# Three page buffers, with the low half of x written over x

### Which function is being tuned?

```python
z = rms_norm(h, norm_g) @ w_in                  # latent, rope key, retention k and v
ckv = rms_norm(ckv, kvnorm_g); kpe = rope(kpe, pos)
S = S * s_dec + einsum('bjhd,bjhe->bhde', kb * k_dec, vb)      # retention state
...
ckv_past = pool_ckv[page_table].reshape(DB, -1, KV_LORA)       # 16384 tokens x 256
kpe_past = pool_kpe[page_table].reshape(DB, -1, MLA_ROPE)      # 16384 tokens x 64
s_past = einsum('bqhc,bkc->bhqk', q_lat, ckv_past) + einsum('bqhr,bkr->bhqk', q_pe, kpe_past)
p = softmax(s * MLA_SCALE); out = einsum('bhqk,bkc->bqhc', p, ckv_past)
```

### What was edited?

- There is a third buffer for a step's latents, `nat2`. Step g + 3 is gathered once the values of step g are added. The rope keys keep two buffers, so a gather also waits for the transpose of the step two before.
- The room for it comes from `xl`, which is now placed over `xr`: the low half overwrites x. The load of x for block s therefore waits until the products of block s - 2 are finished (`pr_ok`), where it waited for that block's low half (`x_lo`).
- The gain on GpSimd and the high half on ScalarE move from p = 0 to p = 1, the low half on VectorE from p = 1 to p = 2. The sum of squares stays at p = 0.
- SyncE issues the store of the last latents ahead of the load of x.
- Before its first slot GpSimd gathers three steps, the third after the first transpose.

```diff
--- before.py
+++ after.py
@@ -66,6 +66,7 @@
 VW = KVL + 2
 SLOTS = 3 * OTHERS
 FIRST_SLOT = 2
+NATS = 3
 
 
 class Room:
@@ -769,9 +770,12 @@
 
     with ExitStack() as ctx:
         r = Room(nc, ctx, "pp")
-        xr = [r.sb(f"xr{j}", [P, KD, P]) for j in range(2)]
+        xr, xl = [], []
+        for j in range(2):
+            xr.append(r.sb(f"xr{j}", [P, KD, P]))
+            xl.append(nc.alloc_sbuf_tensor_at(f"pp_xl{j}", [P, KD, P], F32R, offset=nc.sbuf_base - 4 * D))
         xh = [r.sb(f"xh{j}", [P, KD, P], F32R) for j in range(2)]
-        xl = [r.sb(f"xl{j}", [P, KD, P], F32R) for j in range(2)]
+        nat2 = r.sb("nat2", [P, TPP, KVL])
         rows = r.sb("rows", [P, D])
         rot = [r.sb(f"rot{j}", [P, 3 * (HD // 2 + ROPE // 2)]) for j in range(2)]
         gain = r.sb("gain", [P, KD])
@@ -794,7 +798,7 @@
         pe_sin = r.sb("pe_sin", [P, ROPE])
         latent = [r.sb(f"latent{j}", [P, KVL]) for j in range(2)]
         pe2 = r.sb("pe2", [P, 2, ROPE])
-        nat, kp, turned = held.nat, held.kp, held.turned
+        nat, kp, turned = held.nat + [nat2], held.kp, held.turned
         none = r.sb("none", [P, TQ * QR])
         negated = r.sb("negated", [P, TQ * QR])
         probs = r.sb("probs", [P, TQ * QR])
@@ -813,7 +817,7 @@
         x_in = [r.sem(f"x_in{j}") for j in range(2)]
         rot_in = [r.sem(f"rot_in{j}") for j in range(2)]
         lat_out = [r.sem(f"lat_out{j}") for j in range(2)]
-        nat_in = [r.sem(f"nat_in{j}") for j in range(2)]
+        nat_in = [r.sem(f"nat_in{j}") for j in range(NATS)]
         HALF = HD // 2
         R64 = 3 * HALF
         CONSTS = 16 * 2
@@ -829,7 +833,7 @@
                 def load(s):
                     j = s % 2
                     if s >= 2:
-                        sp.wait_ge(x_lo, s - 1)
+                        sp.wait_ge(pr_ok, 3 * (s - 1))
                     sp.dma_start(xr[j][:, :, :], t["x_oth_t"][s]).then_inc(x_in[j], 16)
                     if s >= 1:
                         sp.wait_ge(sum_ok, s)
@@ -853,10 +857,10 @@
                 load(1)
                 load_rotation(1)
                 for s in range(OTHERS):
+                    if s >= 1:
+                        store(s - 1)
                     if s + 2 < OTHERS:
                         load(s + 2)
-                    if s >= 1:
-                        store(s - 1)
                     if s + 2 < OTHERS:
                         load_rotation(s + 2)
                     if s == 0:
@@ -870,11 +874,11 @@
 
             @block.gpsimd
             def _(pool):
+                def apply_gain(s):
+                    pool.wait_ge(x_in[s % 2], 16 * (s // 2 + 1))
+                    pool.tensor_tensor(xr[s % 2][:, :, :], xr[s % 2][:, :, :], gain[:, :].unsqueeze(2).to_broadcast([P, KD, P]), ALU.mult).then_inc(xg_ok, 1)
+
                 def prepare(s):
-
-                    if s:
-                        pool.wait_ge(x_in[s % 2], 16 * (s // 2 + 1))
-                        pool.tensor_tensor(xr[s % 2][:, :, :], xr[s % 2][:, :, :], gain[:, :].unsqueeze(2).to_broadcast([P, KD, P]), ALU.mult).then_inc(xg_ok, 1)
                     pool.wait_ge(sum_ok, s + 1)
                     pool.tensor_scalar(mean[:, s:s + 1], total[:, s:s + 1], 1.0 / D, EPS, ALU.mult, ALU.add).then_inc(mean_ok, 1)
                     pool.wait_ge(mean_ok, s + 1)
@@ -903,21 +907,32 @@
                 pool.wait_ge(const_in, CONSTS)
                 for g in range(2):
                     gather(pool, t, keep, g, nat[g], kp[g], nat_in[g])
+                pool.wait_ge(turn_ok, 1)
+                gather(pool, t, keep, 2, nat[2], kp[0], nat_in[2])
                 for n in range(SLOTS):
                     s, p = divmod(n, 3)
                     if p == 0 and s + 1 < OTHERS:
                         prepare(s + 1)
+                    if p == 1 and s + 1 < OTHERS:
+                        apply_gain(s + 1)
                     if p == 2:
                         weigh(s)
                     g = step_at(n - 2)
-                    if g is not None and g + 2 < STEPS:
+                    if g is not None and g + NATS < STEPS:
                         pool.wait_ge(pv_ps, g + 1)
-                        gather(pool, t, keep, g + 2, nat[g % 2], kp[g % 2], nat_in[g % 2])
+                        pool.wait_ge(turn_ok, g + 2)
+                        gather(pool, t, keep, g + NATS, nat[g % NATS], kp[(g + NATS) % 2], nat_in[g % NATS])
                     if p == 0:
                         latent_root(s)
 
             @block.scalar
             def _(act):
+                def add_squares(s):
+                    act.wait_ge(rows_in, 16 * (s + 1))
+                    if s >= 1:
+                        act.wait_ge(sum_ok, s)
+                    act.activation(squares[:, :], rows[:, :], ACT.Square, accum_out=total[:, s:s + 1]).then_inc(sum_ok, 1)
+
                 def high(s):
                     j = s % 2
                     if s == 0:
@@ -925,11 +940,7 @@
                         act.wait_ge(x_in[0], 16)
                         for i in range(KD):
                             act.activation(xh[0][:, i, :], xr[0][:, i, :], ACT.Copy, scale=gain[:, i:i + 1]).then_inc(x_hi0, 1)
-                    act.wait_ge(rows_in, 16 * (s + 1))
-                    if s >= 1:
-                        act.wait_ge(sum_ok, s)
-                    act.activation(squares[:, :], rows[:, :], ACT.Square, accum_out=total[:, s:s + 1]).then_inc(sum_ok, 1)
-                    if s == 0:
+                        add_squares(0)
                         return
                     act.wait_ge(xg_ok, s)
                     if s >= 2:
@@ -980,6 +991,8 @@
                 for n in range(SLOTS + 3):
                     s, p = divmod(n, 3)
                     if p == 0 and s + 1 < OTHERS:
+                        add_squares(s + 1)
+                    if p == 1 and s + 1 < OTHERS:
                         high(s + 1)
                     if step_at(n) is not None:
                         exp(step_at(n))
@@ -1040,11 +1053,11 @@
                     dve.tensor_copy(pe2[:, 1, :], pe2[:, 0, :]).then_inc(norm_ok, 1)
 
                 def turn(g):
-                    dve.wait_ge(nat_in[g % 2], 32 * (g // 2 + 1))
+                    dve.wait_ge(nat_in[g % NATS], 32 * (g // NATS + 1))
                     if g >= 1:
                         dve.wait_ge(s_ps, g)
                     dve.transpose(turned[:, 0:KVL // QR, :, :].rearrange("p c x q -> p x c q"),
-                                  nat[g % 2][:, :, :].rearrange("p x (c q) -> p x c q", q=QR))
+                                  nat[g % NATS][:, :, :].rearrange("p x (c q) -> p x c q", q=QR))
                     dve.transpose(turned[:, KVL // QR:, :, :].rearrange("p c x q -> p x c q"),
                                   kp[g % 2][:, :, :].rearrange("p x (c q) -> p x c q", q=QR)).then_inc(turn_ok, 1)
 
@@ -1076,11 +1089,11 @@
                         turn(step_at(n + 1))
                     if step_at(n) is not None:
                         new_low(step_at(n))
-                    if p == 1 and s + 1 < OTHERS:
-                        low(s + 1)
                     if p == 1 and s < OTHERS:
                         norm_latents(s)
                         rotate_keys(s)
+                    if p == 2 and s + 1 < OTHERS:
+                        low(s + 1)
 
             @block.tensor
             def _(pe):
@@ -1141,7 +1154,7 @@
                     pe.wait_ge(p_ok, g + 1)
                     for x in range(TQ):
                         for j in range(QUADS):
-                            mm = pe.matmul(ps_o[j * QR:j * QR + ROWS_Q, :], p_turned[:, x, j, :], nat[g % 2][:, TQ * j + x, :],
+                            mm = pe.matmul(ps_o[j * QR:j * QR + ROWS_Q, :], p_turned[:, x, j, :], nat[g % NATS][:, TQ * j + x, :],
                                            start=(x == 0), stop=(x == TQ - 1))
                     mm.then_inc(pv_ps, 1)
 
```

### What does the profiler show before the change?

One profiled execution on the slowest core, in us unless ns is written; L12 is line 12 of the kernel. 1 busy time (PEld: TensorE's weight loads), 2 busy tenths in 40 slices (PEclk: granted clock), 3 DMA queues, 4 the chain that ended last, 5 costly groups with the idle time before them and its releaser, 6 DMA issues. The chain is left out here.

```text
span 720.0 us, 12472 instructions; the slowest of 8 cores (699.9 to 720.0 us)
## 1 busy us (share of the span) xinstructions
PE 622.9 (87%) x5042; PEld 520.7 (72%) x5042; DVE 337.5 (47%) x711; ACT 228.6 (32%) x485; POOL 178.2 (25%) x217
## 2 busy tenths in 40 slices
PE   4897998998479969979979889999599998968794
PEld 4897998998468757868768677888376867655572
DVE  3667445474163335434433453432473364331894
ACT  5243354333223221232213312231343334141441
POOL 1057100290232351253323312321140000000441
PEclk9999999999699998999999989999699999989797
DMA  8783458853664442362445424270590000000811
GB/s 220 235 266 91 124 168 234 252 161 125 199 189 147 148 156 80 135 220 70 124 177 148 148 83 140 75 240 10 149 354 1 1 0 1 1 1 15 279 72 59
DMA packets 35133, 95.38 MB, mean 132 GB/s; under 512 B 4930, under 2 KB 16898, under 8 KB 32516
## 3 DMA queue, kind: packets, MB, share of 16 engines
q1 hardware_dynamic: 31492, 73.61, 33.3%
q0 software_dynamic: 3584, 20.97, 8.6%
HBM read 84.38 MB, written 10.19 MB: 131 GB/s over the span
## 5 line engine op out<-in xcount | busy, mean ns | idle before, releaser
L157 PE MATMUL pp_ps<-kv_high,pp_xh 128*128 128x320 f32 (+1 forms) x336 | 128.5, 383 | 6.9 <-DVE pp_xl L1006 6.9
L158 PE MATMUL pp_ps<-kv_low,pp_xh 128*128 128x320 f32 (+1 forms) x336 | 124.5, 370 | 0.0
L159 PE MATMUL pp_ps<-kv_high,pp_xl 128*128 128x320 f32 (+1 forms) x336 | 124.3, 370 | 0.0
L1046 DVE STREAM_TRANSPOSE held_places<-held_places 128x2048 f32<-128x2048 f32 x16 | 36.9, 2308 | 97.3 <-DMA held_places<-cache_kpe,keep_index 97.3
L157 PEld LDWEIGHTS pp_ps<-kv_high,pp_xh 128*128 128x128 f32 x336 | 64.6, 192 | 17.4 <-DVE pp_xl L1006 7.2
L159 PEld LDWEIGHTS pp_ps<-kv_high,pp_xl 128*128 128x128 f32 x336 | 64.3, 191 | 10.3
L157 PE MATMUL op_ps<-op_xh,op_wh 128*128 128x258 f32 x192 | 59.3, 309 | 14.3 <-DVE op_xl L483 10.0
L158 PEld LDWEIGHTS pp_ps<-kv_low,pp_xh 128*128 128x128 f32 x336 | 64.6, 192 | 9.1
L477 DVE TENSOR_TENSOR op_wl<-op_raw,op_wh 128x1024 fp32r<-128x1024 f32 x32 | 40.7, 1272 | 57.3 <-ACT op_wh L397 57.3
L158 PE MATMUL op_ps<-op_xl,op_wh 128*128 128x258 f32 x192 | 56.4, 294 | 0.0
L159 PE MATMUL op_ps<-op_xh,op_wl 128*128 128x258 f32 x192 | 56.3, 293 | 0.0
(11 more groups left out here) (326 smaller groups left out, 1355.6 us busy)
## 6 DMA issues: line engine op xcount, KB each, us to landing
op_raw<-w_tiles SPq DMA_DIRECT2D x42, 512.0 KB, 5.0
pp_xr<-x_oth_t SPq DMA_DIRECT2D x14, 512.0 KB
pp_rows<-x_oth SPq DMA_DIRECT2D x14, 512.0 KB
mg_w_rest<-w_out SPq DMA_DIRECT2D x9, 512.0 KB, 9.6
pp_rot<-rot_oth SPq DMA_DIRECT2D x14, 144.0 KB, 2.2
s_lat<-pp_latent SPq DMA_DIRECT2D x14, 128.0 KB
late_shared<-s_lat SPq DMA_DIRECT2D x2, 896.0 KB, 8.2
late_gate<-s_gate SPq DMA_DIRECT2D x1, 1548.0 KB
```

The source lines that it names most:

```text
L157: pe.matmul(out, high_w, high_x, start=start, stop=False)
L158: pe.matmul(out, high_w, low_x, start=False, stop=False)
L159: return pe.matmul(out, low_w, high_x, start=False, stop=stop)
L1046: dve.transpose(turned[:, 0:KVL // QR, :, :].rearrange("p c x q -> p x c q"), nat[g % 2][:, :, :].rearrange("p x (c q) -> p x c q", q=QR))
```

### What were the times without the change?

| | us |
|---|---|
| median of 3 runs | 725.86 (716.66 to 785.78) |
| profiled execution | 722.12 |
| its span, slowest core (core 6) | 720.0 |
| span of the 8 cores | 699.9 to 720.0 |
| TensorE matmuls busy | 622.9 (87%) |
| VectorE busy | 337.5 (47%) |
| ScalarE busy | 228.6 (32%) |
| GpSimd busy | 178.2 (25%) |

### What was expected?

The prediction took TensorE to bound the changed stage, losing time by waiting. From 720 us it took 20 us of page waits and added 31 us of stalls from late rows: 731 us, range 714 to 748.

### What happened to the run time?

Run time went up by 3.9%.

| | before | after |
|---|---|---|
| median of the comparison | 726.35 us (716.66 to 785.78) | 752.34 us (749.52 to 758.24) |
| ratio | | 1.039, 95% interval 1.025 to 1.053 |
| span of the profiled run, slowest core | 720.0 us (core 6) | 747.7 us (core 3) |
| spans of the 8 cores | 699.9 to 720.0 us | 730.4 to 747.7 us |

The change made the kernel 3.9% slower.

A forecast was written before the change was run, and what follows sets the result against it.

The forecast's parts named there:

- Nearly all waits on the transposed pages go, but for the first: TensorE in the changed stage: three buffers remove some 20 us of waits on the slowest core, 11 us on the others.
- The rows come late: Start of a block's first slot: rows queued behind x delay ScalarE's squares, so TensorE stalls about 30 us on every core.
- five first slots: First slots of five even blocks: rows and ScalarE's work take 7.7 us against 5.8, a stall of 2 us each.
- six others: First slots of six odd blocks: about a microsecond shorter, with a gather still in flight; 3 to 4 us stall each.
- The landing time: Even first slots: x and then the rows, issued together, land about 6.2 us after the slot begins.
- The sum: Slowest core's whole time: 720 us less 20 us of page waits plus 31 us of new stalls gives 731 us.
- The 20 us taken off: Waits for transposed pages on the slowest core, 23.9 us before, of which some 20 us would go.
- The way to the other side: Rows landing a little sooner, or stalls overlapping TensorE's existing waits, cost only 10 us; the time is about 709 us.

### Why the prediction missed

The main cause of the loss is the load of x by rows, which the sum of squares on ScalarE reads. Its own wait was not changed: it stands behind the load of x in the same queue, and that load now waits until the three products of the block two before are finished. ScalarE comes to the squares within a microsecond of that moment and then stands idle until the rows land (75.9 us in 13 blocks on core 3, 8.0 us at most), the exponentials or the copied probabilities stand behind the squares, and TensorE waits for those. With the row load issued ahead of x and all else as changed, the kernel took 700.07 us in place of 752.34 us, a ratio to the kernel before of 0.974 with an interval of 0.961 to 0.988. With the late row load alone put into the kernel before it took 748.41 us, a ratio of 1.043.

Point by point:

- *Nearly all waits on the transposed pages go, but for the first.* Right. On the mean core they fell from 18.5 to 2.7 us. With the row load repaired, the third buffer made the stage 21.6 us shorter than two buffers did (287.3 against 308.9 us, means over the cores).
- *The rows come late and TensorE waits about 2 us in each of five first slots and 3 to 4 us in six others, together 30 us.* The mechanism was right, and so were the counts, five and six. On core 3 the first kind took 9.8 us in all, 2.0 us each, and the second 26.3 us, 4.4 us each; together they were 34.3 us on the mean core. The landing time that the prediction worked out for the first kind, 6.2 us, was near (5.3 to 7.0 us without a gather in flight); beside a gather issued 2.0 us earlier the rows needed 7.9 to 8.7 us, and this the estimate of 3 to 4 us held too low.
- *The sum: 720 - 20 + 31 = 731 us.* This is the step that failed: it forecast a change of 11 us, and 26 us were measured, 752.34 against 726.35 us; the range ended at 748 us. On the mean core the stage grew by 29.1 us, and each term of the sum can be set beside what was measured there. The gain on the pages was 15.8 us, where the sum took off 20 (and allowed 11 us for the cores other than the slowest); the new waits were 34.3 us and not 31. Two terms were put at nothing: TensorE's wait for the normed latents grew by 2.8 us, from 3.7 to 6.5 us, and its matmuls were busy for 7.5 us longer, the largest of the four. (Small waits of 0.3 us are left over.) Besides, the sum starts from the 720 us of one profiled execution, and the median beside the changed kernel was 726.35 us.
- *The 20 us taken off* were those of core 6, which had most of these waits in that execution, while every core got the new ones. Core 6 itself came out near the forecast, at 734.6 us; the slowest were core 3, from 703.9 to 747.7 us, and core 0, from 699.9 to 747.0 us, which had 16.2 and 14.5 us of such waits to lose. As the slowest core sets the time, a gain on one core counts only down to the next. Nor is the slowest always the same: in two other runs of the kernel before it was core 0 (of 720.44 us) and core 3 (of 714.86 us).
- *The latents.* Before, TensorE waited for them three to five times on each core, 1.0 us at most. Now GpSimd gathers a third step before its first slot and waits 8.0 us for the first transpose to do so; its root for the latents comes behind that, and TensorE then waits 3.4 us in the first block on core 3. With the row load ahead and two page buffers, without that third gather, there was no such wait on any core. One more, of 2.4 us on core 3, comes late in the stage; with the row load ahead it was gone.
- *The matmuls.* The sum had no term for the clock. The granted clock in the stage fell from 0.97 to 0.93. After one wait of 5.41 us it was at 0.50, the lower level of 1.2 GHz, and the 16 matmuls that add up the values took 1.91 us, where 16 of them took 1.06 us before. The Trainium skill says in "TensorE: Matmul & The Clock Gate", Part 1, that "the default state is throttled, and activity releases the throttle"; the trace agrees with that here, with 0.50 in the idle stretch and at its end. On the two slowest cores the matmuls were busy for 12.2 (core 0) and 13.6 us (core 3) longer. That the clock makes up all of this was not shown by a run of its own.
- *The way to the other side, that the late rows would cost only 10 us*, did not come about. It needed the rows some microseconds sooner: with the rows issued ahead of x but after the same wait, ScalarE still waited 57.8 us for them in 13 blocks (75.9 us with the change, both on core 3), and the kernel took 738.82 us.

The overlay of the low half and the moved split, which gave the room, are not the main cost. With them, two page buffers and the row load ahead, the kernel took 730.55 us, a ratio of 1.017 with an interval of 1.001 to 1.034, and TensorE waited as long in the stage as before (22.0 against 22.4 us). Whether the small rest comes from the later x, from the order in which the queue stores, or from the clock stays open.

### What carries over to other kernels?

When a load is made to wait for something later, list every transfer that stands behind it in the same queue, and ask of each when its reader wants it; here a load that the change never meant to touch turned a ratio to before of 0.974 into one of 1.039. Put the transfer with the early permission ahead of the one with the late permission. When a new wait is priced, take it on every core, and add what TensorE loses at the lower clock after it.

### What did the runs show of the hardware?

- A wait of TensorE can cost more than its own length. After the 5.41 us wait the granted clock was 0.50 in the 2 us windows from 280 to 284 us, and the matmuls just behind it took 1.91 us against 1.06 us for the same 16 at full clock. Of two waits of nearly one length on that core, 2.80 and 2.82 us, the first was followed by 1.91 us and the second by 1.06 us.
- A gather issued by GpSimd shares the DMA engines with the loads of SyncE's queue. On core 3, 1 MB in two loads was there 5.3 to 7.0 us after its issue in eight blocks with no gather about and 7.9 to 8.7 us in three with one issued 2.0 us before, at 361 to 401 GB/s in the busiest stretches of one of these. The Trainium skill, "DMA: Bandwidth & Descriptors", under "Issuing engines are not separate DMA queues", says that transfers started by different engines run on the same 16 DMA engines and interleave; these blocks agree.
- Issuing the second of two 512 KB loads first brought it 1.4 us sooner on average on core 3 (57.8 against 75.9 us in 13 waits), where 512 KB at the 348 GB/s seen in the trace before would make 1.5 us.
